# A gather ring of a mixture layer: two gathers a slot with semaphores of their own, in eight buffers instead of fifteen

## The chip, the cores and the metric

The kernel runs on all 8 cores of one Trainium2 chip. Each core holds 32 of the 256 latent tokens and computes their output from start to end; the cores exchange nothing. The time is that of the slowest core in device microseconds, the median of the timed runs. A core has five engines with instruction streams of their own: PE (matrix products), DVE (vector), ACT (scalar functions), POOL (GpSimd) and SP, which here only issues transfers. They meet through semaphores alone.

## The reference

One layer of a diffusion backbone in float32: adaLN modulation, attention of two kinds, an output projection, and then a channel mixer that retrieves single-neuron experts. The change lies in that mixer alone:

```python
def block(xb):
    q = (xb @ w_q).reshape(tb, PEER_HEADS, 2, PEER_QDIM // 2)
    s = jnp.einsum('thpd,hpnd->thpn', q, keys)
    s_top, i_top = lax.top_k(s, PEER_TOPK)
    cand = s_top[:, :, 0, :, None] + s_top[:, :, 1, None, :]
    cand_idx = i_top[:, :, 0, :, None] * PEER_NKEYS + i_top[:, :, 1, None, :]
    best, pos = lax.top_k(cand.reshape(tb, PEER_HEADS, PEER_TOPK * PEER_TOPK), PEER_TOPK)
    experts = jnp.take_along_axis(cand_idx.reshape(tb, PEER_HEADS, -1), pos, axis=-1)
    gates = jax.nn.softmax(best, axis=-1)
    u_sel = u[experts]
    v_sel = v[experts]
    act = jax.nn.gelu(jnp.einsum('td,thkd->thk', xb, u_sel), approximate=False)
    return jnp.einsum('thk,thkd->td', gates * act, v_sel)
```

Each token picks 16 experts in each of 8 heads, 128 in all. An expert is a row u and a row v of 1024 numbers. The dot of the token with u, through gelu and times the gate, weighs v.

## The kernel before, in words

The attention and the projections fill the first 147 us. They stream weights through SP's queue; the last of these loads, four of 1 MB for the adaLN gate of the mixer (`ada`, blocks GT2 and GT2 + 1), are issued at 148 us. Two further large loads, of `wq` and `keys`, are issued before them.

Then comes the mixer. The 128 partitions hold 4 groups of heads by 32 tokens, so that the 8 heads of 32 tokens become 2 passes (e = 0, 1) over 128 partitions, and each partition needs 2 x 16 = 32 experts: the 32 slots. DVE finds them in four batches of 8 (function `experts`): the best sums of two lists, their positions, the two key numbers and from them the number of the expert, which goes as an integer to `expert[:, slot]`. Each batch raises `expert_ready`.

POOL runs over the slots in order and issues one gather for each: row `expert[p, s]` of `in_uv` goes to partition p. A row of `in_uv` is u and v side by side, 8 KB, so a gather is 1 MB. The buffers are a ring of GBUF = 15: eight in `place13`, four in `place2` and three in `place5`, which are free by then. Before gather s, POOL waits until slot s - 15 has been used, by the dot (`dot_done`) and by the products (`row_used`). It also waits for the batch's numbers, and at slot 4 for the scores (`s_done`), since the buffers from 4 on lie where the keys were. The last slot alone is gathered in two halves, u and then v, with numbers 2e and 2e + 1 in a table of half rows, which DVE computes for this slot only (L851 to L854).

DVE waits for a slot's gather (`gathered`), multiplies u with the token and sums (the dot, L870), ACT takes gelu of the sum (L547), and DVE makes from it and the gate a 128 x 32 matrix with one entry a row (`weigh`, L861). With that matrix as weights PE adds the slot's v rows into one PSUM bank (L1166), 4 groups of 256 columns. `weigh(s - 1)` stands behind dot s in DVE's order.

Two pieces of other work stand in the middle of the slots. On PE, behind slot 0's products, come the two late blocks of the gate (`late_block`: L905, L913, L935). On DVE, behind dot 2, come the rows and copies that belong to them (L584, L715). Both must be passed before slot 1's products, and before dot 3.

Behind slot 31: ACT squares and sums (L549), PE adds over the groups (L1174), DVE and POOL make the inverse root (L558, L345), DVE the result (L889), and SP stores it (L336).

The lines of POOL's loop:

```python
for s in range(SLOTS):
    if s % TOP8 == 0:
        pool.wait_ge(expert_ready, s // TOP8 + 1)
    ...
    if s >= GBUF:
        pool.wait_ge(row_used, s - GBUF + 1)
        pool.wait_ge(dot_done, s - GBUF + 1)
```

Of the kernel before, what the change touches and what calls it, by code (L numbers as in the profile page):

```python
# [8 lines left out]
D = 1024  # L9
# [3 lines left out]
P = 128  # L13
# [12 lines left out]
NK = 128  # L26
# [31 lines left out]
GBUF = 15  # L58
# [28 lines left out]
def program(nc, x_d, c_d, cst_d, rotq_d, tab_d, mask_d, gain_d, b_d, bias_d, ada_d, wk_d, wqa_d, wv_d, wo_d, wq_d, keys_d,  # L87
# [7 lines left out]
    with whole:  # L95
# [86 lines left out]
        expf = on("expf", [P, 2, TOPK])  # L182
        expert = on("expert", [P, SLOTS], u32)

        last_uvf, last_uv = abf[:, 0, 0:2], ab[:, 0, 0:2]
# [20 lines left out]
        last_ready, last_gathered = sem("last_ready"), sem("last_gathered")  # L206
        sh2_rows_ready, sh2_ready, hN_copied = sem("sh2_rows_ready"), sem("sh2_ready"), [
            sem("hN_copied_even"), sem("hN_copied_odd")]
        gathered = [sem(f"gathered{k}") for k in range(GBUF)]
        dve_step, pool_step = sem("dve_step"), sem("pool_step")  # L210
# [59 lines left out]
        def gather_buffer(k):  # L270
            place, j = ((place13, k), (place2, k - 8), (place5, k - 12))[(k >= 8) + (k >= 12)]
            return place[:, j * 2 * D:(j + 1) * 2 * D]
# [67 lines left out]
        def _(pool):  # L340
# [35 lines left out]

            for s in range(SLOTS):
# [8 lines left out]
                if s < SLOTS - 1:  # L386
                    nc.gpsimd.indirect_dma_start(  # L387
                        out=gather_buffer(s % GBUF), out_offset=None, in_=uv_d[:, :],
                        in_offset=bass.IndirectOffsetOnAxis(ap=expert[:, s:s + 1], axis=0)
                    ).then_inc(gathered[s % GBUF], 16)  # L390

            pool.wait_ge(last_ready, 1)
            for k, done in enumerate((gathered[(SLOTS - 1) % GBUF], last_gathered)):
                nc.gpsimd.indirect_dma_start(  # L394
                    out=gather_buffer((SLOTS - 1) % GBUF)[:, k * D:(k + 1) * D], out_offset=None,
                    in_=uv_d.rearrange("e (k n) -> (e k) n", k=2),
                    in_offset=bass.IndirectOffsetOnAxis(ap=last_uv[:, k:k + 1], axis=0)).then_inc(done, 16)
# [155 lines left out]
        def _(dve):  # L553
# [252 lines left out]
            def experts(e, ranks, among, n):  # L806
# [13 lines left out]
                own.link(v.scalar_tensor_tensor(expf[:, e, ranks], ijs[:, e, 0, ranks], float(NK),  # L820
                                                ijs[:, e, 1, ranks], ALU.mult, ALU.add))
                at = TOPK * e + ranks.start
                v.tensor_copy(expert[:, at:at + TOP8], expf[:, e, ranks]).then_inc(expert_ready, 1)  # L823

            for e in range(2):

# [37 lines left out]
            for s in range(SLOTS):  # L864
                dve.wait_ge(gathered[s % GBUF], 16 * (s // GBUF + 1))
                if s == SLOTS - 1:
                    weigh(s - 1)
# [432 lines left out]
```

## Time and profile before

| | us |
|---|---|
| median of 3 timed runs | 277.48 (277.19 to 277.55) |
| the profiled execution itself | 280.16 |
| span of its slowest core, core 4 | 278.3 |
| spans of the other cores | 274.7 to 278.0 |
| PE, DVE, ACT, POOL busy in that span | 175.5, 126.8, 57.3, 55.6 |
| DVE's dots (L870), 32 of them | 39.2 |
| POOL's gathers (L387), 31 of them | 34.6 |
| moved by the gathers' queue (q0) | 33.56 MB |
| moved by SP's queue (q1) | 53.86 MB |

The span runs from a core's first instruction to its last; the execution's own time has 1.8 us more around it. The page cuts the span into 40 slices and gives each engine's busy share in tenths. The windows give the same for chosen stretches, with the DMA engines' busy share and what they moved. A timeline row is a start, a duration, the engine, the line, the operation, and in brackets how long the engine had been idle before it and what ended that. POOL's row for a gather is the time in which it writes the orders for the transfer; when the data has landed is given by a row of its own, counted from the start of the issue.

### The profile page before, as it was taken

How to read it: one execution, taken by the hardware profiler on the slowest of the kernel's cores; microseconds unless marked ns; L12 is line 12 of the kernel's file. 1: busy time of each engine (PE TensorE's matmuls, PEld its weight loads, DVE VectorE, ACT ScalarE, POOL GpSimd, SP SyncE). 2: the span in 40 equal slices, each digit the busy share in tenths (PEclk: the TensorE clock that was granted, in tenths of full speed). 3: DMA queues.
4: the chain of work that ended last, by engine and by line, in shares of the span. 5: the costliest groups of instructions: out<-in, count | busy, mean ns of one | idle time of the engine just before them, and what ended most of it. 6: DMA issues, size and time to landing. Idle time of an engine off the chain costs nothing.

```text
span 278.3 us, 3446 instructions; the slowest of 8 cores (274.7 to 278.3 us)
## 1 busy us (share of the span) xinstructions
PE 175.5 (63%) x1318; PEld 88.4 (32%) x1318; DVE 126.8 (46%) x315; ACT 57.3 (21%) x139; POOL 55.6 (20%) x60
## 2 busy tenths in 40 slices
PE   0049599899999989999787800058474334333433
PEld 0005376687639855672122300011110000000011
DVE  0341743718561432003612099852795444544462
ACT  1532711733240340100521300110010000000000
POOL 2010401406010100000000037730377443000000
PEclk9999999999999999999977965556855555555555
DMA  6999999999999999999999989999999999999940
GB/s 109 332 346 341 334 328 350 325 339 329 327 333 345 320 360 339 310 338 333 333 346 334 331 287 326 311 345 334 338 328 345 341 336 338 349 321 343 325 150 19
DMA packets 12375, 87.80 MB, mean 315 GB/s; under 512 B 1908, under 2 KB 2196, under 8 KB 4040
## 3 DMA queue, kind: packets, MB, share of 16 engines
q1 hardware_dynamic: 7248, 53.86, 58.3%
q0 software_dynamic: 4752, 33.56, 35.8%
q10 hardware_dynamic: 360, 0.19, 0.3%
q8 instruction: 10, 0.16, 0.2%
q14 instruction: 5, 0.04, 0.0%
HBM read 87.46 MB, written 0.13 MB: 315 GB/s over the span
## 4 chain that ended last, share of the span: by engine, by line
PE 38%; DMA 25%; issue 21%; DVE 9%; POOL 3%; ACT 1%; SPq 1%; POOLq 0%; DVEq 0%; ACTq 0%
DMA ada<-in_ada 15%; DMA place<-in_uv,expert 10%; PE PB L1091 6%; PE PB L905 6%; PE PB L961 4%; PE PB L963 4%; PE PB L962 4%; PE PB L1140 3%; PE PB L1023 2%; PE PB L935 2%; PE PB L1102 1%; PE PB L1033 1%; POOL place L354 1%; PE PB L1014 1%; POOL place L394 1%
## 5 line engine op out<-in xcount | busy, mean ns | idle before, releaser
L1166 PE MATMUL PB<-place,bias 128*32 128x256 f32 x256 | 33.5, 616 | 67.9 <-DVE bias L861 67.9
L870 DVE CUSTOM_DVE_ANT_0 place<-place,kT 128x1024 f32<-128x1024 f32 x32 | 39.2, 1225 | 32.3 <-DMA place<-in_uv,expert 32.1
L905 PE MATMUL PB<-ada,cS 128*32 128x512 f32 x192 | 30.0, 706 | 24.0 <-DMA ada<-in_ada 24.0
L387 POOL DMA_INDIRECT place<-in_uv,expert x31 | 34.6, 1115 | 52.6 <-DVE expert L823 23.1
L1166 PEld LDWEIGHTS PB<-place,bias 128*32 128x32 f32 x256 | 7.5, 139 | 93.2 <-issue 93.2
L961 PE MATMUL PB<-h_hi,wk_hi 128*128 128x512 f32 (+1 forms) x64 | 23.7, 370 | 1.0 <-DVE h_lo L591 1.0
L547 ACT ACTIVATE gelu<-dots 128x1 f32<-128x1 f32 x32 | 6.5, 203 | 84.0 <-DVE dots L870 80.7
L963 PE MATMUL PB<-h_hi,wk_lo 128*128 128x512 f32 (+1 forms) x64 | 22.9, 358 | 0.0
L962 PE MATMUL PB<-h_lo,wk_hi 128*128 128x512 f32 (+1 forms) x64 | 22.9, 357 | 0.0
L345 POOL TENSOR_TENSOR arms<-stat,mhalf 128x1 f32<-128x1 f32 x4 | 2.2, 555 | 87.7 <-DVE stat L558 87.7
L1091 PE MATMUL PB<-place 128*128 128x384 f32 (+1 forms) x64 | 17.7, 435 | 0.0
L905 PEld LDWEIGHTS PB<-ada,cS 128*32 128x32 f32 x192 | 4.4, 116 | 35.5 <-issue 22.3
L961 PEld LDWEIGHTS PB<-h_hi,wk_hi 128*128 128x128 f32 x64 | 12.0, 188 | 5.5 <-issue 3.3
L1091 PEld LDWEIGHTS PB<-place 128*128 128x128 f32 x64 | 10.8, 190 | 7.1 <-issue 1.3
L354 POOL TENSOR_SCALAR place<-place,g1c,modc 128x256 f32<-128x256 f32 x8 | 7.1, 896 | 28.9 <-DVE g1c L617 28.9
L597 DVE TENSOR_TENSOR wk_lo<-place,wk_hi 128x512 fp32r<-128x512 f32 x16 | 11.8, 776 | 2.2 <-ACT wk_hi L433 2.2
L963 PEld LDWEIGHTS PB<-h_hi,wk_lo 128*128 128x128 f32 x64 | 12.0, 187 | 1.3
L962 PEld LDWEIGHTS PB<-h_lo,wk_hi 128*128 128x128 f32 x64 | 12.0, 188 | 1.1
L433 ACT CAST wk_hi<-place 128x512 fp32r<-128x512 f32 x16 | 9.3, 622 | 13.8 <-DMA place<-in_wk 13.8
L935 PE MATMUL PB<-rows,rep 128*128 128x512 f32 x16 | 10.4, 753 | 1.6 <-DVE rows L584 1.6
L861 DVE TENSOR_SCALAR bias<-rep,gelu,gate 128x32 f32<-128x32 f32 x32 | 9.5, 297 | 0.4 <-ACT gelu L547 0.3
L1140 PE MATMUL PB<-place,kTn 128*32 128x512 f32 x64 | 8.8, 710 | 0.5 <-ACT kTn L527 0.5
(175 smaller groups left out, 208.8 us busy)
## 6 DMA issues: line engine op xcount, KB each, us to landing
ada<-in_ada SPq DMA_DIRECT2D x24, 1024.0 KB, 16.6
place<-in_wq SPq DMA_DIRECT2D x4, 2048.0 KB, 21.9
place<-in_wk SPq DMA_DIRECT2D x8, 512.0 KB, 24.1
place<-in_wqa SPq DMA_DIRECT2D x2, 2048.0 KB, 25.8
place<-in_wo SPq DMA_DIRECT2D x2, 2048.0 KB, 25.4
place<-in_wv SPq DMA_DIRECT2D x1, 4096.0 KB, 22.8
place<-in_x SPq DMA_DIRECT2D x4, 512.0 KB, 9.9
place<-in_keys SPq DMA_DIRECT2D x1, 1024.0 KB, 27.3
```

Of the source, the lines that this page charges most:

```text
L354: nc.gpsimd.tensor_scalar(hT[:, c, 0:CTX], hT[:, c, 0:CTX], g1c[:, c, 1:2], shift(c, 1), ALU.mult, ALU.add).then_inc(hc_ready, 1)
L387: nc.gpsimd.indirect_dma_start(out=gather_buffer(s % GBUF), out_offset=None, in_=uv_d[:, :], in_offset=bass.IndirectOffsetOnAxis(ap=expert ...
L597: v.tensor_tensor(wk_lo[:, u, :, :], wk[:, u, :, :], wk_hi[:, u % KRING, :, :].bitcast(f32), ALU.subtract).then_inc(wk_lo_ready, 1)
L870: v.tensor_tensor_reduce(products, gather_buffer(s % GBUF)[:, 0:D], h2, 1.0, 0.0, ALU.mult, ALU.add, accum_out=dots[:, s:s + 1]).then_inc( ...
L905: last = mm(PB[bank][groups[g], :], cS[:, c, :], ada[:, n % RING, g, :], start=(half == 0), stop=(half == 1))
L935: mm(PB[late_bank(b)[1]][:, :], lat, rows[:, b % 2, :], start=True, stop=True).then_inc(bc_done, 1)
L961: mm(PB[bank][:, 0:n], wk_hi[:, u % KRING, e, :], h_hi[:, c, 0:n], start=(c == 0), stop=False)
L962: mm(PB[bank][:, 0:n], wk_hi[:, u % KRING, e, :], h_lo[:, c, 0:n], start=False, stop=False)
L963: last = mm(PB[bank][:, 0:n], wk_lo[:, u, e, :], h_hi[:, c, 0:n], start=False, stop=(c == NC - 1))
L1091: last = mm(out[:, 0:n], hN[:, t, c * P:(c + 1) * P], PT[:, t, 0:n], start=(t == 0), stop=(t == 2))
L1140: last = mm(PB[1][groups[g], :], h2T[:, c, :], wq[c // 4][:, c % 4, 512 * g:512 * (g + 1)], start=(c == 0), stop=(c == NC - 1))
L1166: last = mm(PB[4][groups[g], 0:T], wS[:, s % 4, :], gather_buffer(s % GBUF)[:, D + T * g:D + T * (g + 1)], start=(s == 0), stop=(s == SLOT ...
```

## The change

The ring has 8 buffers, all in `place13`. Each slot has two gathers, u and then v, of half rows of 4 KB, and each half has a semaphore of its own: DVE's dot waits for `gathered`, PE's products for `v_gathered`. The numbers of the half rows, 2e for u and 2e + 1 for v, are computed for all slots in `experts`, by two more instructions in each batch; those that the last slot alone had are gone. Both halves of slot s wait, as one gather did, until slot s - 8 has been used by the dot and by the products. At the end the v gathers of the last two slots stand behind the u gathers of both. DVE's order at the last slot becomes that of all others: dot 31, then `weigh(30)`.

```diff
-GBUF = 15
+GBUF = 8
+AHEAD = 2
...
+        v_gathered = [sem(f"v_gathered{k}") for k in range(GBUF)]
...
         def gather_buffer(k):
-            place, j = ((place13, k), (place2, k - 8), (place5, k - 12))[(k >= 8) + (k >= 12)]
-            return place[:, j * 2 * D:(j + 1) * 2 * D]
+            return place13[:, k * 2 * D:(k + 1) * 2 * D]
...
+            def gather(s, k, done):
+
+                nc.gpsimd.indirect_dma_start(
+                    out=gather_buffer(s % GBUF)[:, k * D:(k + 1) * D], out_offset=None,
+                    in_=uv_d.rearrange("e (k n) -> (e k) n", k=2),
+                    in_offset=bass.IndirectOffsetOnAxis(ap=expert[:, k, s:s + 1], axis=0)).then_inc(done, 16)
...
-                if s < SLOTS - 1:
-                    nc.gpsimd.indirect_dma_start(
-                        out=gather_buffer(s % GBUF), out_offset=None, in_=uv_d[:, :],
-                        in_offset=bass.IndirectOffsetOnAxis(ap=expert[:, s:s + 1], axis=0)
-                    ).then_inc(gathered[s % GBUF], 16)
-
-            pool.wait_ge(last_ready, 1)
-            for k, done in enumerate((gathered[(SLOTS - 1) % GBUF], last_gathered)):
-                nc.gpsimd.indirect_dma_start(
...
+                gather(s, 0, gathered[s % GBUF])
+                if s < SLOTS - AHEAD:
+                    gather(s, 1, v_gathered[s % GBUF])
+            for s in range(SLOTS - AHEAD, SLOTS):
+                gather(s, 1, v_gathered[s % GBUF])
...
-                own.link(v.scalar_tensor_tensor(expf[:, e, ranks], ijs[:, e, 0, ranks], float(NK),
+                rows_of = expf[:, e, :, ranks]
+                own.link(v.scalar_tensor_tensor(rows_of[:, 1, :], ijs[:, e, 0, ranks], float(NK),
                                                 ijs[:, e, 1, ranks], ALU.mult, ALU.add))
+                own.add(v.tensor_scalar(rows_of[:, 0, :], rows_of[:, 1, :], 2.0, None, ALU.mult))
+                own.link(v.tensor_scalar(rows_of[:, 1, :], rows_of[:, 1, :], 2.0, 1.0, ALU.mult, ALU.add))
                 at = TOPK * e + ranks.start
-                v.tensor_copy(expert[:, at:at + TOP8], expf[:, e, ranks]).then_inc(expert_ready, 1)
+                v.tensor_copy(expert[:, :, at:at + TOP8], rows_of).then_inc(expert_ready, 1)
...
-            last_expert = expf[:, 1, TOPK - 1:TOPK]
-            own.add(v.tensor_scalar(last_uvf[:, 0:1], last_expert, 2.0, None, ALU.mult))
-            own.link(v.tensor_scalar(last_uvf[:, 1:2], last_expert, 2.0, 1.0, ALU.mult, ALU.add))
-            v.tensor_copy(last_uv, last_uvf).then_inc(last_ready, 1)
...
-                if s == SLOTS - 1:
-                    weigh(s - 1)
...
-                if 0 < s < SLOTS - 1:
+                if s:
                     weigh(s - 1)
...
-                pe.wait_ge(gathered[s % GBUF], 16 * (s // GBUF + 1))
-                if s == SLOTS - 1:
-                    pe.wait_ge(last_gathered, 16)
+                pe.wait_ge(v_gathered[s % GBUF], 16 * (s // GBUF + 1))
```

POOL's order of gathers before, from its first on: fifteen without a wait for a buffer (the waits for `expert_ready` and `s_done` are those for numbers and scores), then one for each slot that comes free.

```order
L387 DMA place13<-in_uv,expert 128x2048 [waits expert_ready]
L387 DMA place13<-in_uv,expert 128x2048 x3
L387 DMA place13<-in_uv,expert 128x2048 [waits s_done]
L387 DMA place13<-in_uv,expert 128x2048 x3
L387 DMA place2<-in_uv,expert 128x2048 [waits expert_ready]
L387 DMA place2<-in_uv,expert 128x2048 x3
L387 DMA place5<-in_uv,expert 128x2048 x3
L387 DMA place13<-in_uv,expert 128x2048 [waits dot_done,row_used]
```

The same place on POOL now: sixteen halves, and from the seventeenth on the wait for a used slot, which the second half of a slot does not repeat.

```order
L378 DMA place13<-in_uv,expert 128x1024 [waits expert_ready]
L378 DMA place13<-in_uv,expert 128x1024 x7
L378 DMA place13<-in_uv,expert 128x1024 [waits s_done]
L378 DMA place13<-in_uv,expert 128x1024 x7
L378 DMA place13<-in_uv,expert 128x1024 [waits dot_done,row_used,expert_ready]
L378 DMA place13<-in_uv,expert 128x1024
L378 DMA place13<-in_uv,expert 128x1024 [waits dot_done,row_used]
L378 DMA place13<-in_uv,expert 128x1024
```

The first wait for a used slot has moved from the sixteenth slot to the ninth. On PE the order of the work is what it was; here are its first slots before, with the late blocks between slot 0 and slot 1 (`gathered0` and so on are the semaphores of the buffers).

```order
L1166 MATMUL PB4<-place13,bias 32x256 [waits w_ready,gathered0]
L1166 MATMUL PB4<-place13,bias 32x256 x3
L905 MATMUL PB6<-ada,cS 32x512 [waits ada_loaded0]
L905 MATMUL PB6<-ada,cS 32x512 x3
L913 MATMUL PB6<-brow,cst 32x128 x4
L905 MATMUL PB6<-ada,cS 32x512 [waits ada_loaded1]
L905 MATMUL PB6<-ada,cS 32x512 x3
L935 MATMUL PB7<-rows,rep 128x512 [waits rows_ready]
```

Behind these rows the second late block follows in the same way, and then slot 1. Now the lines are 4 less and the slots wait for `v_gathered0` and so on; nothing else has moved on PE.

## Rows read from the trace of the kernel before

**Rows 1.** Spans of the cores, with their mean granted TensorE clock.

```profile
core 4: 278.3 us, clock 0.792
core 5: 277.7 us, clock 0.807
```

**Rows 2.** The page's groups: busy us, mean ns, idle before, what ended it.

```profile
L870 DVE CUSTOM_DVE_ANT_0 place<-place,kT 128x1024 f32<-128x1024 f32 x32 | 39.2, 1225 | 32.3 <-DMA place<-in_uv,expert 32.1
```

**Rows 3.** Windows, core 4: stretch, PE, PEld, DVE, ACT, POOL, PEclk, DMA share, GB/s.

```profile
165.00:170.00 5.00, 0.00 (x0) 0.00 (x0) 4.62 (x20) 0.00 (x0) 3.78 (x5) 0.50 0.84 280
195.00:200.00 5.00, 2.23 (x19) 0.64 (x18) 3.67 (x7) 0.20 (x1) 1.61 (x1) 1.00 0.99 342
...
268.00:270.00 2.00, 0.00 (x0) 0.00 (x0) 1.45 (x3) 0.20 (x1) 0.00 (x0) 0.50 0.13 51
```

**Rows 4.** Timeline of core 4, dots and gathers between 212 and 222 us.

```profile
212.18 1.23 DVE L870 CUSTOM_DVE_ANT_0 place<-place,kT 128x1024 f32<-128x1024 f32 x1 [1.83 <-DMA place<-in_uv,expert]
212.49 1.73 POOL L387 DMA_INDIRECT place<-in_uv,expert  x1 [0.30 <-issue]
...
221.04 0.94 POOL L387 DMA_INDIRECT place<-in_uv,expert  x1 [2.27 <-PE PB L1166]
221.32 1.23 DVE L870 CUSTOM_DVE_ANT_0 place<-place,kT 128x1024 f32<-128x1024 f32 x1 [1.80 <-DMA place<-in_uv,expert]
```

**Rows 5.** Timeline of core 4, dot 30 and slot 31's products.

```profile
268.50 1.23 DVE L870 CUSTOM_DVE_ANT_0 place<-place,kT 128x1024 f32<-128x1024 f32 x1 [2.20 <-DMA place<-in_uv,expert]
...
272.22 1.08 PE L1166 MATMUL PB<-place,bias 128*32 128x256 f32 x8 [0.19 <-DVE bias L861]
```

**Rows 6.** Timeline of core 4, POOL: gathers 0, 14 and 16.

```profile
163.91 1.20 POOL L387 DMA_INDIRECT place<-in_uv,expert  x1 [23.07 <-DVE expert L823]
...
181.56 1.43 POOL L387 DMA_INDIRECT place<-in_uv,expert  x1 [0.30 <-issue]
...
198.31 1.61 POOL L387 DMA_INDIRECT place<-in_uv,expert  x1 [12.07 <-issue]
```

**Rows 7.** Timeline of core 4: DVE in `experts` and before dot 0; PE's slots 0, 1.

```profile
161.78 0.17 DVE L810 TENSOR_SCALAR ab<-pos 128x8 uint32<-128x8 uint32 x1
...
162.06 0.17 DVE L813 CAST abf<-ab 128x16 f32<-128x16 uint32 x1
...
180.64 0.15 DVE L852 TENSOR_SCALAR abf<-expf 128x1 f32<-128x1 f32 x1
...
180.96 1.22 DVE L870 CUSTOM_DVE_ANT_0 place<-place,kT 128x1024 f32<-128x1024 f32 x1
...
183.93 1.08 PE L1166 MATMUL PB<-place,bias 128*32 128x256 f32 x8 [23.90 <-DVE bias L861]
...
196.87 0.64 PE L1166 MATMUL PB<-place,bias 128*32 128x256 f32 x8
```

**Rows 8.** One gather by line L387, core 4: slot 8's issue and its landing.

```profile
L387 POOL DMA_INDIRECT place<-in_uv,expert x1: 938/938/938, 174.1 to 174.1; - x1
...
DMA to landing us min/median/max: 23.8/23.8/23.8
```

**Rows 9.** Timeline of core 5, POOL: gather 16.

```profile
199.38 1.60 POOL L387 DMA_INDIRECT place<-in_uv,expert  x1 [10.09 <-issue]
```

**Rows 10.** One gather by line L387, core 5: slot 8's issue and its landing.

```profile
L387 POOL DMA_INDIRECT place<-in_uv,expert x1: 933/933/933, 172.6 to 172.6; - x1
...
DMA to landing us min/median/max: 25.8/25.8/25.8
```

**Rows 11.** One gather by line L394, core 4: the last v half's issue and landing.

```profile
L394 POOL DMA_INDIRECT place<-in_uv,ab x1: 934/934/934, 232.7 to 232.7; - x1
...
DMA to landing us min/median/max: 38.2/38.2/38.2
```

**Rows 12.** DMA issues: the output's store, KB, us from issue to landing.

```profile
out_dram<-kTn SPq DMA_DIRECT2D x1, 128.0 KB, 1.7
```

**Rows 13.** Windows, core 5, the same columns as rows 3.

```profile
165.00:170.00 5.00, 0.00 (x0) 0.00 (x0) 4.58 (x20) 0.00 (x0) 3.88 (x5) 0.50 1.00 395
```

More of the change, by code:

```diff
@@ L181, in program @@
         ijs = on("ijs", [P, 2, 2, TOPK])
-        expf = on("expf", [P, 2, TOPK])
-        expert = on("expert", [P, SLOTS], u32)
-        last_uvf, last_uv = abf[:, 0, 0:2], ab[:, 0, 0:2]
+        expf = on("expf", [P, 2, 2, TOPK])
+        expert = on("expert", [P, 2, SLOTS], u32)
         gate = on("gate", [P, 2, TOPK])
@@ L205, in program @@
         wq_loaded = [sem(f"wq_loaded{k}") for k in range(4)]
-        last_ready, last_gathered = sem("last_ready"), sem("last_gathered")
         sh2_rows_ready, sh2_ready, hN_copied = sem("sh2_rows_ready"), sem("sh2_ready"), [
@@ L385, in _ @@
                     pool.wait_ge(dot_done, s - GBUF + 1)
-                if s < SLOTS - 1:
-                    nc.gpsimd.indirect_dma_start(
-                        out=gather_buffer(s % GBUF), out_offset=None, in_=uv_d[:, :],
-                        in_offset=bass.IndirectOffsetOnAxis(ap=expert[:, s:s + 1], axis=0)
-                    ).then_inc(gathered[s % GBUF], 16)
-            pool.wait_ge(last_ready, 1)
-            for k, done in enumerate((gathered[(SLOTS - 1) % GBUF], last_gathered)):
-                nc.gpsimd.indirect_dma_start(
-                    out=gather_buffer((SLOTS - 1) % GBUF)[:, k * D:(k + 1) * D], out_offset=None,
-                    in_=uv_d.rearrange("e (k n) -> (e k) n", k=2),
-                    in_offset=bass.IndirectOffsetOnAxis(ap=last_uv[:, k:k + 1], axis=0)).then_inc(done, 16)
+                gather(s, 0, gathered[s % GBUF])
[3 more added lines that the diff above has]
+                gather(s, 1, v_gathered[s % GBUF])
             inverse_root(arms[:, 3:4], stat[:, S_F + 1:S_F + 2], fvar_ready, frms_ready)
```

## The prediction

> **What bounds the kernel now.** I read the spans of the cores first, then the page, then the windows of the slowest core, and last its timelines from 160 us on. Two cores of one die end last and 0.6 us apart, core 4 at 278.3 us and core 5 at 277.7 us [rows 1]; a change that hits one harder makes that one the clock of the kernel, so both are worked out below. The costliest DVE group of the last stage is the dot of a slot, L870: 39.2 us busy in 32 dots of 1.225 us, and nearly all of its 32.3 us of waiting ended with a gather's landing [rows 2]. So this stage waits for transfers and not for an engine. The windows say the same: the DMA engines are busy at a share of 0.99 and move 342 GB/s while DVE, PE and POOL have room [rows 3]. The pace can be read off the dots that wait: dot 12 starts at 212.18 us and dot 30 at 268.50 us [rows 4, 5], 18 slots in 56.3 us, 3.13 us for a slot of 1 MB. In a stage like this an edit costs time if it leaves the DMA queue empty, and gains time only behind the last landing.
>
> **How far the queue runs ahead.** Before, POOL issues gather 0 at 163.91 us and gather 14 at 181.56 us, fifteen of them at some 1.26 us each, then must wait for buffers; gather 16, which waits until slot 1 has been used (row_used at 2), starts at 198.31 us [rows 6]. That late time has its reason on PE: slot 0's products start at 183.93 us and slot 1's only at 196.87 us [rows 7], because the two late blocks of the adaLN gate stand between them in PE's order and DVE turns to them too, after its third dot. So for some 13 us no buffer comes free. Before, this is covered: fifteen slots are queued. Gather 8, issued at 174.1 us, lands 23.8 us later, at 197.9 us [rows 8], and the share of DMA between 195 and 200 us stays at 0.99 [rows 3] because gathers 9 to 14 stand behind it.
>
> **The change, part by part.**
>
> *Eight buffers instead of fifteen.* Slot 8 now waits for slot 0, and slot 9 for slot 1: the very condition on which gather 16 waits now. So slots 0 to 8 are all that is queued when the pause begins, and slot 9's u cannot be issued before 198.31 us on core 4 and 199.38 us on core 5 [rows 6, 9]. Slot 8 has landed by then: 197.9 us on core 4, and 172.6 + 25.8 = 198.4 us on core 5 [rows 8, 10]. The queue runs dry, with nothing else left to load.
>
> *The row numbers.* In each of the four passes of `experts` two small DVE instructions are added, one independent and one that the next waits for. The pair L810 and L812, of the same kind and width, takes from 161.78 to the start of L813 at 162.06 us, 0.28 us; four pairs are 1.12 us. The three instructions for the last slot go: L852 starts at 180.64 us and the first dot at 180.96 us, 0.32 us [rows 7]. That is +0.8 us ahead of dot 0, and so ahead of the late blocks and of slot 9's issue; POOL's very first gather is 0.28 us later, which costs nothing as long as older loads fill the DMA engines.
>
> *Size of the pause.* The issuing instruction of that gather takes 1.61 us on core 4 and 1.60 us on core 5, since it meets a dot [rows 6, 9]. Slot 9's data therefore starts at 198.31 + 0.8 + 1.61 = 200.7 us on core 4 and 199.38 + 0.8 + 1.60 = 201.8 us on core 5, at the earliest. From slot 8's landing that is 2.8 and 3.4 us: the lower end. The upper end: the 16 engines don't finish together. At the end of the kernel the last half lands at 232.7 + 38.2 = 270.9 us [rows 11] while between 268 and 270 us the DMA share is only 0.13 [rows 3], so most engines are done up to 2.9 us before the slowest; and a new transfer in an empty queue needs some latency, bounded by the 1.7 us from issue to landing of the small output store [rows 12]. Upper ends 2.8 + 2.9 + 1.7 = 7.4 and 3.4 + 2.9 + 1.7 = 8.0 us. I take half of the spread and no latency, since the spread grows again within a few slots and the slowest engine sets the landings: 4.2 us on core 4 and 4.8 us on core 5.
>
> *Two gathers a slot.* 64 issues instead of 33. Each is 0.94 us and a step of 0.30 us, so 2.5 us a slot against a pace of 3.13 us: POOL fits, barely. But the gather that started at 212.49 us, inside the dot of 212.18 us, took 1.73 us, while that of 221.04 us, started just before the dot of 221.32 us, took 0.94 us [rows 4]: only a gather's start is held up by a dot. With one delayed gather a slot costs POOL 1.73 + 0.30 + 0.94 + 0.30 = 3.27 us, 0.14 us over the pace, 3.1 us over the 22 slots after the pause. Lower end 0: the gap between two dots is 3.13 - 1.23 = 1.9 us, and two starts 1.24 us apart fit into it. I take 0.8 us, since after the pause there is no backlog that would cover a late issue, and behind each waiting gather all later ones queue. The Trainium skill, "SBUF — State Buffer", section "SBUF: two separate sides", says that GpSimd cannot write descriptors while a DVE operation holds the shared port, so that transfers appear blocked; by it the larger price, 3.1 us, would apply. The trace agrees for a start inside a dot and not for the rest of a gather.
>
> *Half rows of 4 KB.* The bytes are the same. The only such gathers before are the last two, behind row 268.50: 1 MB landed in 2.4 us against the pace of 3.13. Ends: a gain of 0.7 us a slot if that were the rate and not an emptying queue, a loss of nothing seen; I take zero.
>
> *The tail.* The order at the end becomes u30, u31, v30, v31. Before, v31 is there at 270.9 us, but PE begins slot 31 at 272.22 us [rows 5, 11], after dot 30, dot 31 and the weight. Now both dots are over while v30 and v31 travel, so PE starts with v31's landing: -1.3 us. Ends: 0 if the weight is late all the same, -3.7 us if the whole way from dot 30's start were hidden. What follows (squares, mean, root, output) is unchanged. That u and v have own semaphores helps no slot in between: a buffer comes free with the products, which need v.
>
> **The sum.** Core 5: 277.7 + 4.8 + 0.8 - 1.3 = 282.0 us; core 4: 278.3 + 4.2 + 0.8 - 1.3 = 282.0 us. The slowest span goes from 278.3 to 282.0, +3.7 us. The profiled execution itself took 280.16 us, of which 1.8 us lie around the span, and becomes 283.9 us; it stands 2.7 us above the median of the timed runs, 277.48 us, to which I carry the difference: 281.2 us.
>
> **The rivals.**
>
> *POOL becomes the bound.* The pause opens, and after it two gathers a slot with one held up set the pace, with the latency added: +3.7 + 2.3 = 283.5 us, and up to 285.2 us with 1.7 us of latency. For it: no backlog after the pause, and 3.27 against 3.13 us. Against it: gathers find the gap behind a dot.
>
> *The idle time is given back.* While core 5's engines were full at 395 GB/s, core 4 ran at 280 GB/s in the same stretch of its own span [rows 3, 13]; if neighbours share one source, a pause of one feeds the other. At the pace each core draws 1.049 MB in 3.13 us, 335 GB/s, so of a pause only (2 x 335 - 395) / (2 x 335) = 41% is lost: 2.0 us instead of 4.8, net +1.5 us, 279.0 us. Against it: both cores pause at nearly the same time, so there is nobody to profit. The Trainium skill, "HBM Reference", section "Specifications (TRN2)", states that two cores share one stack and that a core alone streams faster, about 425 against 358 GB/s; that rule is what this rival is, and the one stretch above is all that bears it out.
>
> *The cover holds: faster.* If slot 1's products came early enough that slot 9's data starts before slot 8's has ended, no pause would open and the tail's 1.3 us would be left: 276.2 us. It decides where slots 0 and 1 stand 3 to 6 us closer on PE than the 12.9 us of core 4 (2.8 us to close to the landing, 2.9 us more to the first engine that is done). Nothing in the change shortens the late blocks.
>
> *It does not do what it says.* The ring is shorter but the pause equals the gain at the tail, 277.5 us. That needs the lowest end of each term and more.
>
> **How the numbers follow.** Forecast 0.60 (279.5 to 283.5), POOL bound 0.17 (283.5 to 286), given back 0.12 (278.0 to 279.5), cover 0.06, no change 0.05. A measurement of this kernel tells 0.2%, 0.55 us, from no change. Slower 0.60 + 0.17 + 0.12 = 0.89; within 0.05; faster 0.06. The range leaves out the two last cases, the lower third of the third and the highest part of the second: 278.6 to 285.2 us.
>
> **What would show it.** Right: a dip of the DMA share between 196 and 203 us, on all cores but of different length, POOL idle before the 19th gather until slot 1's products, the first dot 0.8 us later, dot 9 starting on a landing, and PE's slot 31 starting with a landing instead of a weight. POOL's gathers back to back after 203 us with a DMA share under 0.95 would be the first rival; a rate above 350 GB/s after the dip the second. Wrong altogether: a DMA share of 0.99 through 196 to 203 us, or a pause and yet an end under 277 us.

## The result, and the profile after

The changed kernel takes 290.38 us in the median (288.13 to 290.89, 4 runs) beside 277.51 us for the kernel before (277.19 to 278.19, 4 runs): a ratio of 1.0432, interval 1.0395 to 1.0468. It is slower, as forecast, but by 12.9 us instead of 3.7, and the time lies above the range. The profiled execution took 290.32 us. Its cores no longer end close together; these rows answer to [rows 1]:

```profile
core 0: 281.1 us, clock 0.798
core 1: 288.5 us, clock 0.781
core 2: 278.5 us, clock 0.790
core 3: 287.2 us, clock 0.788
core 4: 284.6 us, clock 0.795
core 5: 280.6 us, clock 0.795
```

The slowest is now core 1, with core 3 behind it; both cores that the forecast followed are 4 to 8 us earlier. So there are two questions: what costs every core some 5 us of span, and what costs cores 1 and 3 another 6. On the page (core 1), the DMA engines' busy share and their GB/s in 40 slices:

```profile
DMA  6999999999999999999999999970699999999940
GB/s 174 251 357 341 345 339 341 328 348 335 333 334 340 362 326 332 324 345 324 336 333 336 346 323 338 333 277 5 189 302 313 305 331 349 320 346 327 378 189 18
```

The hole in slices 27 to 29 is the pause that was forecast, but deeper: one slice of 7.2 us moved 5 GB/s. The windows of core 1, then of core 0 and core 4 (stretch, PE, PEld, DVE, ACT, POOL, PEclk, DMA share, GB/s), answer to [rows 3]:

```profile
195.00:200.00 5.00, 4.61 (x25) 0.60 (x24) 1.16 (x3) 0.00 (x0) 0.00 (x0) 0.54 0.00 2
...
262.00:270.00 8.00, 2.23 (x20) 0.56 (x24) 3.56 (x9) 0.61 (x3) 6.65 (x6) 0.50 1.00 328
270.00:276.00 6.00, 3.00 (x24) 0.59 (x24) 2.90 (x6) 0.41 (x2) 0.37 (x1) 0.50 1.03 422
```

```profile
270.00:276.00 6.00, 2.54 (x18) 0.93 (x18) 2.72 (x7) 0.68 (x3) 0.56 (x1) 0.50 0.05 18
```

```profile
195.00:200.00 5.00, 2.30 (x24) 0.57 (x24) 4.26 (x9) 0.41 (x2) 2.76 (x3) 0.89 0.35 103
```

POOL's timeline shows the reason of the hole. On core 1 the sixteenth half is issued at 179.62 us, u8 at 189.04 us when slot 0 has been used, and u9 at 202.42 us, after 11.24 us of waiting for PE's slot 1. On core 4 u9 is issued at 196.53 us:

```profile
179.62 0.94 POOL L378 DMA_INDIRECT place<-in_uv,expert  x1 [0.27 <-issue]
189.04 0.93 POOL L378 DMA_INDIRECT place<-in_uv,expert  x1 [8.48 <-PE PB L1160]
190.24 0.94 POOL L378 DMA_INDIRECT place<-in_uv,expert  x1 [0.27 <-issue]
202.42 0.94 POOL L378 DMA_INDIRECT place<-in_uv,expert  x1 [11.24 <-PE PB L1160]
```

```profile
196.53 0.94 POOL L378 DMA_INDIRECT place<-in_uv,expert  x1 [9.89 <-PE PB L1160]
```

All kernels below are read in two lengths, each from the records of one profiled execution, as a mean over the eight cores: the *stream*, from the start of the first gather to the last landing of the gathers' queue, and the *end*, from there to the end of the span. The idle time of the DMA engines between 185 and 212 us stands beside them: 27 us times one minus the DMA share of that window.

| kernel | buffers, gathers | stream | end | DMA idle 185 to 212 |
|---|---|---|---|---|
| before | 15, one a slot | 106.9 (105.4 to 107.5) | 7.47 | 0.2 |
| changed | 8, two | 112.8 (109.4 to 118.4) | 9.05 | 5.1 |
| b_ring8 | 8, one | 108.7 (107.4 to 110.4) | 7.53 | 2.5 |
| a_late12 | 8, two, late blocks moved | 109.0 (106.7 to 110.9) | 9.01 | 0.5 |
| a_ring15s | 15, two | 110.5 (108.1 to 113.2) | 11.78 | 0.1 |
| a_ring15t | 15, two, throttled | 109.2 (108.4 to 109.7) | 11.58 | 0.1 |
| a_ring15td | the same with a DRAIN | 108.8 (107.9 to 109.5) | 8.72 | 0.1 |
| a_thr4 | 8, two, throttled | 113.8 (111.6 to 118.0) | 9.01 | 5.6 |
| a_rootout | 8, two, root left out | 112.4 (110.4 to 118.3) | 5.81 | 3.0 |
| a_drain | 8, two, with a DRAIN | 112.6 (109.6 to 116.0) | 6.35 | 4.4 |
| b_tail | 15, one, tail of the change | 106.5 (104.6 to 107.7) | 6.65 | 0.3 |
| b_drain | 15, one, with a DRAIN | 105.8 (104.8 to 106.7) | 7.22 | 0.2 |
| b_tail_drain2 | 15, one, both | 105.9 (104.7 to 106.8) | 6.18 | 0.2 |

The six kernels with fifteen buffers and one gather a slot have streams from 105.8 to 106.9 us, so a single stream is good to about 1 us. The changed kernel's +5.9 us of stream and +1.6 us of end are what has to be explained, and core 1's 118.4 us. A ratio with an interval is that of the undisturbed runs alone; where it has none, too few of the runs were undisturbed, and it is that of the medians, and the traces decide there.

### The profile page after: what moved, and what is told of

Same layout as the page of the kernel before. It is cut to its first block, busy times and chain, and to the rows that moved or that the text cites. A ratio compares the mean times of both kernels' runs of the same rounds, so it can differ in the third digit from the quotient of the medians.

```text
span 288.5 us, 3491 instructions; the slowest of 8 cores (278.5 to 288.5 us)
## 1 busy us (share of the span) xinstructions
PE 175.9 (61%) x1318; PEld 88.8 (31%) x1318; DVE 127.6 (44%) x320; ACT 57.7 (20%) x139; POOL 88.0 (30%) x91
## 4 chain that ended last, share of the span: by engine, by line
PE 37%; DMA 21%; issue 14%; POOL 12%; DVE 12%; SPq 1%; ACT 1%; another core or an unknown queue 1%; POOLq 0%; DVEq 0%; ACTq 0%
POOL place L378 11%; DMA ada<-in_ada 9%; DMA place<-in_wq 8%; PE PB L901 7%; PE PB L1087 6%; PE PB L957 4%; PE PB L959 4%; PE PB L958 4%; DMA place<-in_uv,expert 3%; PE PB L1019 2%; PE PB L931 2%; DVE place L866 2%; PE PB L1160 1%; PE PB L1098 1%; PE PB L1029 1%
## 5 line engine op out<-in xcount | busy, mean ns | idle before, releaser
L378 POOL DMA_INDIRECT place<-in_uv,expert x64 | 70.0, 1094 | 60.3 <-PE PB L1160 21.5
L1087 PE MATMUL PB<-place 128*128 128x384 f32 (+1 forms) x64 | 17.7, 435 | 0.0
L432 ACT CAST wk_hi<-place 128x512 fp32r<-128x512 f32 x16 | 9.3, 621 | 10.7 <-DMA place<-in_wk 10.6
L931 PE MATMUL PB<-rows,rep 128*128 128x512 f32 x16 | 9.4, 680 | 1.6 <-DVE rows L583 1.6
## 6 DMA issues: line engine op xcount, KB each, us to landing
place<-in_wk SPq DMA_DIRECT2D x8, 512.0 KB, 23.7
place<-in_wqa SPq DMA_DIRECT2D x2, 2048.0 KB, 23.7
```

The costliest lines, as they stand in the source:

```text
L378: nc.gpsimd.indirect_dma_start(out=gather_buffer(s % GBUF)[:, k * D:(k + 1) * D], out_offset=None, in_=uv_d.rearrange("e (k n) -> (e k) n" ...
L432: nc.scalar.copy(wk_hi[:, u % KRING, :, :], wk[:, u, :, :]).then_inc(wk_hi_ready, 1)
L931: mm(PB[late_bank(b)[1]][:, :], lat, rows[:, b % 2, :], start=True, stop=True).then_inc(bc_done, 1)
L1087: last = mm(out[:, 0:n], hN[:, t, c * P:(c + 1) * P], PT[:, t, 0:n], start=(t == 0), stop=(t == 2))
```

## The experiments

Two more kernels gave no time, the changed one with fifteen buffers and both sets of semaphores (a_ring15) and the changed one with the last pow on DVE (a_rootdve); a_ring15s and a_rootout stand in their place.

**Eight buffers alone (b_ring8).**

```diff
-GBUF = 15
+GBUF = 8
...
-            place, j = ((place13, k), (place2, k - 8), (place5, k - 12))[(k >= 8) + (k >= 12)]
-            return place[:, j * 2 * D:(j + 1) * 2 * D]
+            return place13[:, k * 2 * D:(k + 1) * 2 * D]
```

> The kernel before with eight buffers; one gather a slot stays. Theory 1: the pause alone, POOL's drain short as before: 277.5 + 9 = 286.5 us (285.5 to 287.5), DMA idle between 185 and 212 us of 3 to 11 us by core, the most on cores 1 and 3, and POOL's drain ending 3 us behind the pow. Rival (the recorded prediction's size of the pause, the rest coming from the second gather): 277.5 + 4.8 = 282.3 us. Rival (the pause is long because of the second gather): under 281 us.

Measured 282.99 us beside 280.5 us: 1.0093, interval 1.0053 to 1.0132. It is 2.5 us, neither the 9 of theory 1 nor the 4.8 of the recorded size; the last of the three, that the pause is long because of the second gather, is the one it speaks for. (Why it is longer in the changed kernel is a matter of single cores; see below. Here dot 0 follows the first gather by 17.0 to 17.2 us on all eight.) The stream grows by 1.8 us. On core 5, the one with the longest idle time, the window from 185 to 212 us reads as follows, where before every core has a share of 0.98 to 1.00:

```profile
185.00:212.00 27.00, 18.81 (x120) 3.72 (x116) 14.83 (x31) 1.62 (x8) 10.24 (x10) 0.63 0.82 273
```

So the pause by itself costs 1.8 us on a mean core, and the changed kernel's stream pays 4 us more than that.

**Late blocks behind slot 12 (a_late12).** The changed kernel with `if s == 0` on PE made `if s == 12` and `if s == 2` on DVE made `if s == 14`.

> The changed kernel, eight buffers, with the two late blocks moved from behind slot 0 to behind slot 12 on PE and from behind dot 2 to behind dot 14 on DVE. Theory 1 (what holds the buffers is the stretch between slot 0's and slot 1's products): the same as fifteen buffers, 279.3 us (278.5 to 280.5), no idle DMA between 185 and 212 us, and none behind slot 12 either, since seven slots of 3.13 us then stand queued for a stretch of 13 us. Rival (eight buffers are too few for the stream as such): 285 us or more.

Measured 287.71 us, 1.0287, interval 1.0238 to 1.0337. The mechanism held and the number did not: slot 1's products follow slot 0's by 1.4 us, there is no pause on six of eight cores (core 1, from 185 us) and one of 1.3 and 1.8 us on cores 5 and 7, and yet the stream is 2.1 us longer than before and the end 1.5 us.

```profile
185.00:212.00 27.00, 10.80 (x80) 2.30 (x80) 16.38 (x35) 2.62 (x12) 19.61 (x19) 0.50 1.00 329
```

So two gathers a slot cost something without any pause. Theory 1, the pause as nearly the whole, was wrong.

**Fifteen buffers with two gathers (a_ring15s).** The buffers of before, and one semaphore for both gathers of a slot.

```diff
-GBUF = 8
+GBUF = 15
...
-        v_gathered = [sem(f"v_gathered{k}") for k in range(GBUF)]
+        v_gathered = gathered
...
-                dve.wait_ge(gathered[s % GBUF], 16 * (s // GBUF + 1))
+                dve.wait_ge(gathered[s % GBUF], 32 * (s // GBUF + 1))
```

> The changed kernel with fifteen buffers; the two gathers of a slot raise one semaphore, for which dot and products wait together (30 semaphores of their own are more than there are). No pause is possible then. Theory 2, formed on the runs with eight buffers: beside the pause, the changed kernel pays 2.5 us for POOL's longer closing DRAIN (64 gathers instead of 33 at 0.082 us) and some 2.0 us for a stream of 4 KB packets that runs at 2621 instead of 2674 GB/s over all cores, less 0.75 us at the tail: 3.8 us over before, a ratio of 1.0135 (1.010 to 1.018), and a rate near 2620 GB/s between 212 and 262 us. Theory 1 without the slower stream: +1.75 us, 1.006. Rival (the pause is all): 1.000 or less. Rival (POOL's two gathers bound it): DMA share under 0.95 between 212 and 262 us and 1.02 or more.

Measured 292.37 us, 1.0365, interval 1.0241 to 1.0489: no faster than with eight buffers (285.6 against 283.4 us in the mean of the cores' spans, beside 276.3 for the kernel before), with no pause at all. The DMA share is 0.99 to 1.00 on every core until 212 us. The rival on POOL named a share under 0.95 between 212 and 262 us, and on cores 0 to 3 it is 0.89 to 0.96. But there POOL itself waits, 13.5 to 17.6 us in one piece behind its first thirty-two halves, because slots are used late; its own pace is not the reason. Something new stands in the trace of cores 0 to 3: on core 2 DVE and PE hardly run. Here is what the late rows (L584) waited for on core 2, and the windows of cores 2 and 4:

```profile
L584 DVE TENSOR_TENSOR rows<-PB,g2m x1: 693/693/693, 210.3 to 210.3; 128x512 f32<-128x512 f32 x1
...
  remote: 23.1, 1
```

```profile
185.00:212.00 27.00, 5.64 (x33) 1.57 (x34) 2.80 (x7) 0.41 (x2) 16.25 (x17) 0.56 1.00 327
```

```profile
185.00:212.00 27.00, 16.15 (x124) 3.48 (x120) 16.94 (x36) 1.83 (x9) 20.90 (x21) 0.69 1.00 325
```

The instruction waits for PE's `ada_used`. PE starts the last of those products at 189.92 us, but the record of the semaphore's update stands at 210.23 us. "Remote" is the profile's word for a wait whose end nothing explains. On core 4 the same stretch has six times as much DVE work. On cores 0 to 3 that instruction starts at 205.9 to 210.9 us, 4.8 to 8.3 us after POOL has issued the last of those thirty-two halves; that their issue holds the update back is not shown by this. So semaphore updates can come late, here by 20 us, on the cores of one die. (The end of 11.78 us has a plain reason: with one semaphore for both halves, dot 30 waits for v30 as well, which stands behind u31.)

**Is that what hits cores 1 and 3 in the changed kernel?** DVE's timeline of core 1 from there, at the end of the top-k. Each instruction waits for the one before it on DVE, but starts 0.4 to 1.9 us late. The third one shown waits for ACT's exponential instead, which itself starts at 182.00 us, 1.2 us behind DVE's result:

```profile
176.91 0.43 DVE L816 TENSOR_TENSOR kTn<-kTn,ijf 128x256 f32<-128x256 f32 x1 [0.62 <-DVE kTn L814]
...
180.55 0.17 DVE L825 CAST expert<-expf 128x16 uint32<-128x16 f32 x1 [1.86 <-remote]
...
182.26 0.19 DVE L848 TENSOR_REDUCE gsum<-gate 128x2 f32<-128x32 f32 x1 [1.45 <-issue]
...
184.20 1.23 DVE L866 CUSTOM_DVE_ANT_0 place<-place,kT 128x1024 f32<-128x1024 f32 x1 [0.55 <-DVE gate L850]
```

From the first gather to dot 0 core 1 needs 23.3 us and core 3 23.7, the other six 17.6 to 18.1. Before, cores 5 and 7 needed 21.3 and 20.6 us and the other six 17.0 to 17.2: it was there too, 4 us on two cores, behind fifteen queued slots. With eight it is added to the pause. The two cores are idle for 11.3 and 7.6 us between 185 and 212 us, the others for 2.6 to 5.6. In a_late12, where the pause is moved away, the late cores (5 and 7, dot 0 at 23.5 and 24.4 us) are idle for only 1.3 and 1.8 us, and their streams of 110.7 and 110.9 us are 2.4 us over the mean of the others instead of 5. In every profile with late starts ahead of dot 0 they fall on the two odd cores of one die, 1 and 3 or 5 and 7; b_ring8, and a_ring15t and a_ring15td below, have none.

**POOL throttled (a_ring15t, a_thr4).** Gather s waits until slot s - 4 has landed; once with fifteen buffers (as a_ring15s, for both halves by their one semaphore), once in the changed kernel, whose lines are these:

```diff
+                if s >= 4:
+                    pool.wait_ge(v_gathered[(s - 4) % GBUF], 16 * ((s - 4) // GBUF + 1))
```

> The changed kernel with fifteen buffers and one semaphore for both gathers of a slot, as in the run before with a ratio of 1.0365, and one wait more on POOL: gather s is issued only when slot s - 4 has landed. So POOL no longer issues some thirty gathers in one go, and at most four slots are on their way at a time; 12 us of transfers stand queued at any time. Theory 3 (the semaphore updates that reach DVE and PE late, up to 20 us on four cores in the run without the wait, come from the burst of gathers and their backlog): the late updates go, dot 0 follows the first gather by 17.6 to 18.1 us on all cores, slot 1's products follow slot 0's by 10 to 14 us, and what is left is 2.5 us of DRAIN, 2.0 us of a slower stream and -0.75 us at the tail: ratio 1.0135 (1.010 to 1.018). Rival (the late updates come with the number of gathers in the program or with two gathers a slot, whenever they are issued): 1.03 to 1.04 as without the wait.

> The changed kernel as it is, eight buffers, with the same wait on POOL: gather s only when slot s - 4 has landed. Theory 3: the pause behind slot 8 stays, but the odd cores of one die lose their late updates and pause as long as the others: before + 2.2 (the pause of the kernel with eight buffers and one gather) + 2.5 + 2.0 + 0.5 (row numbers) - 0.75 = 6.5 us, a ratio of 1.023 (1.017 to 1.029). Rival (the late updates do not come from the burst): 1.043 as the changed kernel.

With fifteen buffers: 290.13 us beside 282.04, 1.0287. The steps came as theory 3 says: dot 0 follows the first gather by 17.7 to 18.1 us on all cores, slot 1's products slot 0's by 10.7 to 15.9 us, nothing is late, and the stream is 2.3 us longer than before with no idle time. The time did not come down to 1.0135, since 2.5 us of the end (11.58 against 9.05) are those of the shared semaphore, which I had not counted; how far the rest of the ratio is real, this run doesn't tell. With eight buffers: 292.04 us, 1.035; cores 1 and 3 still lose 2.9 and 4.0 us in late starts ahead of dot 0 instead of 5.7 and 6.1, so the burst of gathers is not all of it. Theory 3 holds in part.

**No gather during the top-k (a_topk_first).** The changed kernel with `pool.wait_ge(expert_ready, 4)` ahead of its first gather.

> The changed kernel in which POOL issues no gather before DVE has all four batches of row numbers. The gathers start some 17 us later, while the older loads are through by 167 to 171 us, so it costs some 10 us and only DVE's way to dot 0 is looked at. If the late semaphore updates on DVE (4 to 6 us in sum on two cores of one die in most profiles) need gathers in flight: no wait over 0.4 us ahead of dot 0 on any core but the one for the scores. If they do not (DVE's own code or the die): again two cores with 4 to 6 us.

A single run, 305.44 us. Ahead of dot 0 nothing starts late on any core. Behind it, when sixteen halves are issued in one go, slot 1's products come 18.2 to 22.6 us after slot 0's on cores 0 to 3 and 10.5 to 14.3 us on cores 4 to 7. So late updates were seen only with gathers in flight; what delays them, and why one die, stays open. Whether the recording of the profile has a part in it was not tried.

**POOL's DRAIN (a_rootout, a_drain, b_drain).** Every engine's program is closed by a DRAIN. In the records of that instruction on POOL it takes, on all eight cores alike:

```
before     33 gathers  3.39 us     b_tail     34 gathers  3.47 us
changed    64 gathers  5.92 us     b_halfpart 64 gathers  5.92 us
a_drain    64 gathers  0.66 us     b_drain    33 gathers  0.67 us
```

That is (5.92 - 3.39) / 31 = 0.082 us for each gather issued. It begins with the last pow, at 282.37 us on core 1 of the changed kernel, and ends at 288.29 us; the other engines, SP the last of them at 285.44 us, are through by then and wait for it. SP's waits at its last line, of before, of the changed kernel, and with a DRAIN put behind the last gather, all on core 1 (us, times, longest):

```profile
SPq L95 <- PEq L95: 0.5, 1, 0.5
```

```profile
SPq L96 <- PEq L96: 3.0, 1, 3.0
```

```profile
SPq L96 <- PEq L96: 0.2, 1, 0.2
```

The edits: in a_rootout DVE multiplies by a constant instead of POOL's pow, which leaves the root out; in the two others

```diff
+            pool.drain()
             inverse_root(arms[:, 3:4], stat[:, S_F + 1:S_F + 2], fvar_ready, frms_ready)
```

> The changed kernel with the last inverse root left out: DVE multiplies by a constant in its place, so the output is not the reference's, and POOL's program ends with the last gather. Theory (POOL's DRAIN of 5.9 us stands behind the pow at the end): the drain moves under the last transfers, the end comes 2.5 us (DRAIN) plus some 0.6 us (the pow and its semaphores) earlier: 290.4 - 3.1 = 287.3 us on a chip where the changed kernel takes 290.4, a ratio to before of 1.032 instead of 1.043. Rival (the drain waits for the last transfers or for the other engines' end): only the 0.6 us go, 1.041.

> The changed kernel with a DRAIN of POOL right behind its last gather, where POOL waits for the variance anyway. If the cost of a DRAIN is settled once for the gathers issued before it, the closing DRAIN falls to under 1 us and the end comes 2.5 us earlier: ratio to before 1.034 instead of 1.043. If each DRAIN goes over all gathers of the program again, the closing one stays at 5.9 us and the ratio at 1.043.

> The kernel before with a DRAIN of POOL behind its last gather and nothing else. The closing DRAIN of 3.4 us shrinks to 0.7 us, but SP's end stands only 0.3 us ahead of POOL's there: -0.3 us, a ratio of 0.999 (0.997 to 1.001); landing to end 7.47 - 0.3 = 7.2 us. Rival (the whole 2.7 us of the DRAIN count): 0.990.

a_rootout: 289.72 beside 280.67 us, 1.032, end 5.81 instead of 9.05 us. a_drain: 289.5 us, 1.031, end 6.35 us: 2.7 us are gone, and the cost of a DRAIN is settled once for the gathers ahead of it. b_drain: 279.29 beside 279.72 us, 0.9988, interval 0.9966 to 1.0010, end 7.22 us: -0.25 us as expected, which the time cannot tell from nothing.

**4 KB packets or the number of gathers (b_halfpart).** The kernel before with two gathers of 64 partitions a slot, whole rows.

```diff
+                    for p in (slice(0, 64), slice(64, P)):
+                        nc.gpsimd.indirect_dma_start(
+                            out=gather_buffer(s % GBUF)[p, :], out_offset=None, in_=uv_d[:, :],
+                            in_offset=bass.IndirectOffsetOnAxis(ap=expert[0:64, s:s + 1], axis=0)
+                        ).then_inc(gathered[s % GBUF], 16)
```

> The kernel before with each slot (but the last) gathered by two gathers of 64 partitions each, whole rows of 8 KB: as many gathers as the changed kernel has (64), but as many and as large packets as before (partitions 64 to 127 take the rows of 0 to 63, so the output is not the reference's). If the slower stream of the two-gather kernels (109.0 us from the first gather to the last landing instead of 106.9) comes from the 4 KB packets: 106.9 us (106.3 to 107.5) here and a rate near 2675 GB/s between 212 and 262 us. If it comes from the number of gathers: 109 us and 2620 GB/s. If POOL's closing DRAIN goes by gathers, it takes 5.9 us here; if by packets, 3.4 us. Time, by packets in the stream and gathers in the DRAIN: +2.5 us, a ratio of 1.009.

332.9 us, 1.1865, interval 1.1817 to 1.1913: it missed everything but the DRAIN, which goes by gathers (5.92 us). Between 212 and 262 us a packet of 8 KB took 573 ns on core 0 here and 382 ns before. As a test of the packets it failed, since a gather of 64 partitions is another thing. What bears on the question are the windows of core 0 from 212 to 262 us, of before, changed and b_halfpart:

```profile
212.00:262.00 50.00, 17.53 (x132) 3.68 (x128) 23.18 (x48) 3.25 (x16) 9.43 (x7) 0.50 0.99 338
```

```profile
212.00:262.00 50.00, 16.35 (x123) 3.62 (x125) 22.20 (x48) 3.24 (x16) 37.20 (x33) 0.50 1.00 329
```

```profile
212.00:262.00 50.00, 19.67 (x154) 4.27 (x146) 25.04 (x52) 3.25 (x16) 36.11 (x32) 0.57 1.02 231
```

Before and after, the engines are busy all the time, so nothing is issued too late, and yet they move 2.7% less here and 2.0% less over all cores (2621 against 2674 GB/s): the loss is inside the packets. One of 4 KB took 197.7 ns in the mean of the eight cores, 2.1% more than half of the 387.5 ns of one of 8 KB. The rate holds over the other runs: seven kernels with one gather a slot move 2659 to 2686 GB/s in this window and seven with two halves 2601 to 2632 (a_ring15s and a_topk_first, whose DMA share falls to 0.89 and 0.90 on single cores there, 2514 and 2544). A small part goes by the number of gathers: each has sixteen packets of 4 bytes of 9 ns, and 241 more of those in this window of core 0 are 0.3% of 16 engines' time. 2.0% of 106.9 us are the 2.1 us by which the streams of a_late12, a_ring15t and a_ring15td are longer (2.1, 2.3 and 1.9). The Trainium skill, "DMA: Bandwidth & Descriptors", section "Why small descriptors are slow (HBM only)", tells of some 3 cycles more for each packet, which moves 32 bytes a cycle, and 32 bytes of metadata for each DMA operation; an estimate by it for 4 KB against 8 KB, if every row is a packet of its own, is 1.2% + 0.4%, some 1.5%, of which no run here shows the parts.

**The good part alone (b_tail, b_tail2, b_tail_drain, b_tail_drain2).** The kernel before with slots 30 and 31 alone in halves, in the order u30, u31, v30, v31.

```diff
+                if s >= SLOTS - 2:
+                    half(s, 0, gathered[s % GBUF])
...
+            for j in range(2):
+                half(SLOTS - 2 + j, 1, last_gathered[j])
```

> The kernel before, fifteen buffers and one gather a slot, in which only slots 30 and 31 are gathered in halves, in the order u30, u31, v30, v31 as in the changed kernel. The tail of the change alone: the changed kernel's stretch from the last landing to the store was 0.75 us shorter, so 277.5 - 0.75 + 0.17 (two more gathers in the DRAIN) = 276.9 us, a ratio of 0.998 (0.995 to 1.000). The recorded prediction's size of the tail, -1.3 us: 0.995. Rival (the two late v gathers come too late in POOL's order): 1.002 or more.

> Once more the kernel before with its last two slots in halves, without the DRAIN, in more rounds: from the last landing to the end 6.65 us instead of 7.47, so 0.8 us less, a ratio of 0.997 (0.995 to 0.999). Rival (nothing is left of it at the slowest core): 0.999 or more.

> The kernel before with its last two slots in halves (u30, u31, v30, v31), which ran at a ratio of 0.9965, and a DRAIN of POOL behind the last gather. POOL's closing DRAIN of 3.5 us falls to 0.7 us; what then ends last is SP, which waits for the stored output and whose own end stands 0.3 us ahead of POOL's in the kernel before: 0.9965 - 0.001 = 0.9955 (0.993 to 0.998). Rival (the DRAIN delays the pow or the core's end counts from elsewhere): 0.9965 or more.

> The kernel before with the last two slots in halves and a DRAIN of POOL behind its last gather, once more, since in its first run most of both kernels' executions were disturbed. Last landing to the end of the span was 6.2 us there against 7.5 us before: 1.2 us less, 280 - 1.2, a ratio of 0.9957 (0.993 to 0.998). Rival (what the end gains is lost elsewhere): 0.998 or more.

b_tail: 279.76 us, 0.9965, interval 0.9941 to 0.9989; repeated, 0.9988, interval 0.9967 to 1.0008. The end is 6.65 and 6.63 us instead of 7.47. With the DRAIN as well: 0.9986, then 0.9983, interval 0.9963 to 1.0003, end 6.2 us. So 0.8 us at the tail and 1.3 us together are there in the ends of the traces, and in the time it is 0.1 to 0.35%, at the bound of what is told from no change. It beats the changed kernel; that it beats the kernel before is shown by one of the three comparisons that have an interval.

**Both throttle and DRAIN (a_ring15td).**

> The first kernel of this call with a DRAIN of POOL behind its last gather, so that the closing DRAIN is short. Theory 3: 2.5 us less than without it: ratio 1.0045 (1.000 to 1.009). What is then left over before is the 4 KB packets, some 2.0 us, less the tail.

286.38 us beside 282.04 us in the medians, and a ratio of 1.0094, interval 1.0017 to 1.0171. End 8.72 us, 2.9 us less than without the DRAIN; with the 1.9 us of stream, that puts it 3.2 us over before. By arithmetic what is left over are the packets and the shared semaphore.

## Why the prediction was wrong, point by point

Three steps failed. "What follows is unchanged" left out POOL's DRAIN (2.5 us more); the half rows were taken at zero (2.1 us); and the pause was sized on cores 4 and 5, while the slowest core became core 1, idle for 11.1 us more than before.

*What bounds the kernel* was right: the stage waits for transfers. Every term that counted emptied the queue, slowed the packets, or lay behind the last landing.

*Eight buffers.* Right: slot 9 waits for slot 1's products, the queue runs dry, and the late blocks are the reason; with them moved (a_late12) the pause is gone.

*The row numbers.* Right in size: dot 0 comes 0.6 us later after the first gather on the even cores and 0.9 us on the odd ones, where no late updates stand before it.

*Size of the pause.* Right for core 4, with 4.2 us forecast and 4.0 us more of idle DMA measured (4.3 against 0.3), and too high for core 5 (2.6 against 0.2 before, with 4.8 forecast). The six cores without late updates are idle for 2.6 to 5.6 us, so that core 4 came out so well is in part luck. It failed as a forecast of the slowest core: "core 4 and core 5" were taken as the cores to follow, and core 5's later gather 16 [rows 9] as its own. Dot 0 stood there 21.3 us behind the first gather: it was one of the two cores with late updates, which in the changed kernel are cores 1 and 3. Core 1 is idle 11.1 us longer than before and pays some 2 us for its packets: 160.9 (first gather) + 118.4 (stream) + 9.2 (end) = 288.5 us, where before it had 164.9 + 105.4 + 7.4 = 277.7 us. That its first gather stands 4.0 us earlier belongs to these two executions and not to the change. That dot 0 stood 21 us behind the first gather on two cores and 17 on six could have been read from the trace of before, core by core.

*Half rows of 4 KB*, "I take zero": wrong, 2.1 us. The only rows had shown the last two gathers at 2.4 us for 1 MB, an emptying queue; they said nothing of a full one.

*Two gathers a slot*, 0.8 us: not seen. The DMA share between 212 and 262 us is 0.99 to 1.00 with 64 gathers.

*The tail*, -1.3 us: right in kind. Both dots are over while the v halves travel, PE's products of slot 30 begin at 279.03 us, 0.3 us before the last landing at 279.32, and the weights of slot 31 are loaded at 279.81 us, when the landing's semaphore is there (core 1; the row of 16 is both slots):

```profile
276.06 1.22 DVE L866 CUSTOM_DVE_ANT_0 place<-place,kT 128x1024 f32<-128x1024 f32 x1 [1.11 <-DMA place<-in_uv,expert]
...
277.43 1.23 DVE L866 CUSTOM_DVE_ANT_0 place<-place,kT 128x1024 f32<-128x1024 f32 x1
...
279.03 1.93 PE L1160 MATMUL PB<-place,bias 128*32 128x256 f32 x16 [0.30 <-DVE bias L859]
279.81 0.27 PEld L1160 LDWEIGHTS PB<-place,bias 128*32 128x32 f32 x8 [0.58 <-DMA place<-in_uv,expert]
...
282.41 0.56 POOL L344 TENSOR_TENSOR arms<-stat,mhalf 128x1 f32<-128x1 f32 x1 [12.04 <-DVE stat L557]
```

By b_tail's ends it is worth 0.8 us; 1.3 us was too much.

*"What follows (squares, mean, root, output) is unchanged"*: the step that failed outright. What follows the pow is POOL's DRAIN, 2.5 us longer with 31 more gathers, and no row of the list had it: the groups of the page leave such instructions out.

*The sum.* On a mean core the change costs 5.9 us of stream and 1.6 us at the end (2.5 of DRAIN, less 0.9 at the tail), 7.5 us, where the forecast had 3.7. Of the 5.9 us, 2.1 are the packets (a_late12, a_ring15t) and 1.8 a pause as with one gather (b_ring8). The other 2.0 are, but for 0.1, by arithmetic, not by a run of their own: dot 0's 0.6 us, and the two late cores, whose streams of 118.4 and 114.9 us stand 5 us over the mean of the others (111.6), 1.3 us on the mean of eight. (a_late12's 2.1 us hold two late cores too; its other six are 1.5 us over before, a_ring15t without any is 2.3.) The time is that of the slowest core and not of the mean, and core 1's stream is 5.6 us over the mean of all eight.

*The rivals.* "POOL becomes the bound" named a time nearest to the result and a mechanism that isn't there. "The idle time is given back" is there at a small scale: from 270 to 276 us, each in its own time, core 1 moves 422 GB/s while core 0 is through (18 GB/s), against 328 when both run, and core 3 moves 417 beside core 2's 22; 6 x 94 / 328 = 1.7 us is an estimate of what core 1 gains by it. The Trainium skill, "HBM Reference", section "Specifications (TRN2)", gives about 425 GB/s for a core that streams alone; the trace agrees. In the pause itself it is not seen: while core 1 stands still, from 196 to 204 us, core 0 moves 207 to 320 GB/s, no more than with both running, and the slowest core keeps its 118.4 us. "The cover holds" and "no change" are out.

## What to carry to other kernels

A shorter ring is priced by the slowest core's worst delay and not by the mean pause: look at every core's distance between the first load and the first use before giving buffers away. Here two cores reached their first use 4 us behind the others before, with 0.7 us more of stream, and 6 us behind them in the changed kernel, with 5 us more. More software gathers cost at the close of the program too, where no busy time shows it; a DRAIN behind the last gather, under transfers that are still travelling, hid it here (2.7 us of end). And this stream, bound by transfers, was slowed 2% by packets of half the size while the DMA engines looked as busy as before.

## What was not expected of the hardware

- POOL's closing DRAIN grows by 0.082 us for each gather that the program issued, whatever the size and number of its packets (3.39 us at 33 and 5.92 us at 64, on all cores); a DRAIN ahead of it leaves 0.66 us.
- Semaphore updates of DVE and PE came late on two or four cores of one die: 4 us in sum before, 6 us in the changed kernel (on the two odd cores of a die in every profile that has such starts ahead of dot 0), 20 us in one step with fifteen buffers and two gathers. They were seen only with gathers in flight and not at all, or less, where POOL was held back; the cause is open.
- Gathers into 64 partitions ran at 231 instead of 338 GB/s with the engines just as busy. Both halves read the same rows there, so whether the source or the destination slows them is open.
